# One SSD block instead of two, with its exponent sums, sample products, skip and mean squares moved

## The edit

The two blocks become one. EA is made tile by tile in the loop (sum_EA on PE, exp_EA on ACT), for all tiles but the first. The first prompt tile comes first and the sample tile second. The product with the sample states writes its two groups to two column groups of TensorE; the new sample states take samples b and b + 4 from two row groups of 32, one right after the other. The skip is added on PE, as a product with a diagonal matrix, into the bank Y; the products on POOL and the sums on DVE for it go. The mean squares are made with a constant matrix as weights and come out on all partitions; three of five tiles are done in the loop, and the spread is gone, with the root read from SBUF. The sample states are loaded in two halves and stored in pairs as they are finished.

```diff
-                dve.scalar_tensor_tensor(halves(c), halves(c), self.norm_w[:, k - 4:k - 3], both(net, 6), ALU.mult, ALU.mult).then_inc(self.normed, 1)
+                dve.scalar_tensor_tensor(halves(c), halves(c), self.norm_w[:, k - 4:k - 3], halves(net.rstd[:]), ALU.mult, ALU.mult).then_inc(self.normed, 1)
...
-    TILE = [4, 0, 1, 2, 3]
+    cum, per, DL = decays.cum_a, decays.per, decays.DL
+    TILE = [0, 4, 1, 2, 3]
+    PAST = {2: 0, 3: 2, 4: 3}
+    PROMPT = {0: 0, 2: 1, 3: 2, 4: 3}
+    PAIRS_AT = {8: (0, 0), 9: (0, 1), 10: (1, 0), 12: (1, 1), 13: (2, 0), 14: (2, 1), 16: (3, 0), 17: (3, 1)}
+    LEFT = [0, 4, 1, 5, 2, 6, 3, 7]
...
+        sb = lambda n, s, at=None: st.enter_context(net.buf(n, s, F32, at))
+        late = net.after_dense - 16384
+        btm, xdd_s, y_tok = sb("btm", [NS, NB, 2, P], late), sb("xdd_s", [NS, 1024], late + 8192), sb("y_tok", [P, 1024], late + 12288)[:, 0:512]
+        hs_s, hs_p = sb("hs_s", [P, NB, 1024]), sb("hs_p", [P, 1024])
...
+        xdt = sb("xdt", [P, 2, 1024], late - 8192)
+        xdd, L = sb("xdd", [P, 2, 1024]), sb("L", [P, 3, 4, P])
...
+                    sp.dma_start(hs_s[:, 4 * h:4 * h + 4], io["ssd_h0"][:, 4 * h:4 * h + 4]).then_inc(ssd_landed[h], 16)
+                net.load_ahead(sp, io["w_mix1"], 6)
+                for b in range(4):
+                    sp.wait_ge(kv_used, kv_no["s", b + 4, 1] + 1)
+                    net.store(sp, io["ssd_s_s"][:, b], hs_s[:, b])
+                    net.store(sp, io["ssd_s_s"][:, b + 4], hs_s[:, b + 4])
+                sp.wait_ge(kv_used, n_kv)
+                net.store(sp, io["ssd_s_p"], hs_p[:])
+                net.all_stored(sp)
+
...
+                def sum_EA(n, g):
+
...
+                    if g == 0:
+                        pe.wait_ge(b_kept, n + 1)
...
+                    for j in range(4):
+                        f = 512 * g + P * j
+                        mm = pe.matmul(net.ps[:, BCB, P * j:P * j + m], two_heads[:, f:f + P], cum[:, cols], start=True, stop=True)
+                    mm.then_inc(EA_sum, 1)
+
+                def from_sample_states():
+                    pe.wait_ge(cm_done, NB)
+                    for b in range(NB):
+                        if b % 4 == 0:
+                            pe.wait_ge(ssd_landed[b // 4], 16)
+                        for g in range(2):
+                            mm = pe.matmul(net.ps[64 * g:64 * g + 64, OFF, :], cm[:, b, g, :], hs_s[:, b, 512 * g:512 * g + 512],
+                                           start=(b == 0), stop=(b == NB - 1), skip_group_check=True)
+                    mm.then_inc(off_s_done, 1)
+
                 def from_state(n, g):
...
+                    if n == 1 and g == 0:
+                        pe.wait_ge(y_kept, 1)
+                    else:
+                        pe.wait_ge(off_used, 2 * (n - 1) + g)
                     if n > 1:
-                        pe.wait_ge(kv_used, kv_no["p", n - 1, g] + 1)
-                    else:
-                        pe.wait_ge(zeroed, 1)
+                        pe.wait_ge(kv_used, kv_no["p", PAST[n], g] + 1)
+                    rows = slice(64 * g, 64 * g + 64)
                     for j in range(4):
                         f = 512 * g + P * j
-                        mm = pe.matmul(net.ps[:, OFF, P * j:P * j + P], hs_p[:, f:f + P], xbc[:, 10 + g, cols], start=True, stop=True)
+                        if n == 1:
+                            mm = pe.transpose(net.ps[:, OFF, P * j:P * j + m], y_tok[rows, P * j:P * j + P], net.ident[rows, rows])
+                        else:
...
                 def new_state(no, key):
                     kind, i, g = key
                     if no >= 2:
-                        pe.wait_ge(kv_used, no - 1)
+                        pe.wait_ge(kv_used, no if kind == "s" and i < 4 else no - 1)
...
                     else:
-                        pe.wait_ge(btm_done, i + 1)
-                        pe.wait_ge(xdd_done, 2)
-                        lhs, rhs = btm[:, i, g, :], xdd_s[:, 512 * g:512 * g + 512]
+                        pe.wait_ge(btm_done, NB)
+                        pe.wait_ge(xdd_done, 4)
+                        rows = slice(32 * (i // 4), 32 * (i // 4) + 32)
+                        lhs, rhs = btm[rows, i, g, :], xdd_s[rows, 512 * g:512 * g + 512]
                     pe.matmul(net.ps[:, KV[no % 2], :], lhs, rhs, start=True, stop=True).then_inc(kv_done, 1)
+
+                def add_skip(n, g):
+                    cols, m = tok(TILE[n])
+                    if n or g:
+                        pe.wait_ge(y_summed, 2 * n + g)
+                    else:
+                        pe.wait_ge(skip_made, 1)
+                    for j in range(4):
+                        pe.matmul(net.ps[:, Y, P * j:P * j + m], skip[:, 4 * g + j, :], xbc[:, 4 * g + j, cols], start=(j == 0), stop=False,
+                                  skip_group_check=True)
+
+                def mean_square(n):
+
+                    cols, m = tok(TILE[n])
+                    pe.wait_ge(squared, 2 * n + 2)
...
+                    for j in range(8):
+                        mm = pe.matmul(out, net.inv_d.broadcast_to([P, P]), zt[:, j, cols], start=(j == 0 and n < 2), stop=(j == 7), skip_group_check=True)
+                    mm.then_inc(rms_done, 1)
 
...
+                        else:
+                            sum_EA(n + 1, 0)
+                    if n and q == 0:
+                        sum_EA(n, 1)
                     if n and q % 2:
                         from_state(n, g)
-                    if q % 2 == 0 and 2 * n + g:
-                        pe.wait_ge(y_summed, 2 * n + g)
+                    if q % 2 == 0:
+                        add_skip(n, g)
                     pe.wait_ge(mixed, s + 1)
                     for i in range(4):
                         hd = 4 * q + i
                         lo, at = 64 * (hd % 2), P * (hd % 8 // 2)
-                        mm = pe.matmul(net.ps[lo:lo + 64, Y, at:at + m], xdt[0:m, n % 2, 64 * hd:64 * hd + 64], L[0:m, s % 3, i, 0:m], start=True, stop=True)
+                        mm = pe.matmul(net.ps[lo:lo + 64, Y, at:at + m], xdt[0:m, n % 2, 64 * hd:64 * hd + 64], L[0:m, s % 3, i, 0:m],
...
                     for no, key in kv_at[s]:
                         new_state(no, key)
...
+                    if s == 3:
+                        from_sample_states()
+                    if s in (16, 17, 18):
+                        mean_square(s - 16)
+                mean_square(3)
+                mean_square(4)
...
+                def exp_EA(n, g):
+
+                    cols, m = tok(TILE[n])
+                    act.wait_ge(EA_sum, 2 * (n - 1) + g + 1)
+                    act.activation(cat[:, 4 * g:4 * g + 4, cols], split_free(net.bank(BCB), j=4, n=P)[:, :, 0:m], ACT.Exp).then_inc(EA_done, 1)
+
...
-                    if s % 2 and s >= 5:
-                        square((s - 5) // 2)
-                square(2 * TT - 2)
+                    if s == 4:
+                        act.wait_ge(off_s_done, 1)
+                        act.wait_ge(net.stored, gla_stored)
+                        act.activation(y_tok, net.bank(OFF), ACT.Copy).then_inc(y_kept, 1)
+                    if q == 3 and n + 1 < TT:
+                        exp_EA(n + 1, 0)
+                    elif q == 0 and n:
+                        exp_EA(n, 1)
...
                     if q % 2:
-                        if n:
+                        if n > 1:
                             pool.wait_ge(off_done, 2 * (n - 1) + q // 2 + 1)
                             decay(8 * (q // 2), hs_p[:, 512 * (q // 2):512 * (q // 2) + 512], TILE[n], 8).then_inc(hp_decayed, 1)
                         if n + 1 < TT:
                             leave(n + 1, q // 2)
-                    if b < NB and (s in (1, 2) or (n and q % 2 == 0)):
+                    if s == 4:
...
+                    if 5 <= s < 5 + NB:
+                        b = LEFT[s - 5]
...
-                        b += 1
-                    if q % 2 == 0:
-                        skip(s // 2)
-                        if s >= 4:
-                            gate(s // 2 - 2)
-                gate(2 * TT - 2)
+                    if q % 2 == 0 and s >= 2:
+                        gate(s // 2 - 1)
 
             @block.vector
             def _(dve):
-                link = Chain(dve, order)
-
                 def scale_xs(n, g):
                     _, m = tok(TILE[n])
                     dve.wait_ge(xs_turned, 2 * n + g + 1)
                     if n > 1:
                         dve.wait_ge(y_done, 4 * (n - 1))
-                    if n > 1:
                         dve.wait_ge(xdd_done, 2 * (n - 1))
...
-                        dve.wait_ge(off_done, 2 * (n - 1) + g + 1)
-                        link(dve.tensor_tensor(out, split_free(net.bank(OFF), j=4, n=P), out, ALU.mult))
-                    dve.wait_ge(y_done, 4 * n + 2 * g + 2)
-                    dve.tensor_tensor(out, y, out, ALU.add).then_inc(y_summed, 1)
```

(153 more changed lines are left out.)

101 lines of the change are left out of this document (19 added, 82 removed).

## What the kernel has to compute

```python
xbc = jax.nn.silu(xbc.astype(F32))
xs, bm, cm = split_cols(xbc, (SSD_INNER, SSD_GROUPS * SSD_STATE, SSD_GROUPS * SSD_STATE))
...
y, ssd_h = ssd_scan(xs * dt[..., None], log_decay, bm, cm, ssd_h0)
y = y + d_skip[:, None] * xs
y = rms_norm(y.reshape(B, T, SSD_INNER) * jax.nn.silu(z.astype(F32)), norm_w)
# in ssd_scan, for every chunk:
CB = jnp.einsum('bclgn,bcsgn->bgcls', Cc, Bc)
y_diag = jnp.einsum('bgcls,bgjcls,bcsgjp->bclgjp', CB, L, X)
states = jnp.einsum('bclgn,bgjcl,bclgjp->bcgjpn', Bc, decay_states, X)
y_off = jnp.einsum('bclgn,bcgjpn,bgjcl->bclgjp', Cc, prev, jnp.exp(A_cum))
```

## Baseline

| what | value |
|---|---|
| median time, three runs | 1926.63 us |
| profiled execution, its own time | 1935.67 us |
| span of its profile | 1933.5 us |
| TensorE (PE) busy in the span | 1829.9 us, 95% |
| VectorE (DVE), ScalarE (ACT), GpSimd (POOL) busy | 1011.5, 704.0, 378.0 us |
| first and second SSD block start | 1225.3, 1260.9 us |
| first matmul of the projection behind | 1384.07 us |

### Profiler output for the unedited kernel

How to read it: one execution, slowest core, us unless ns; L and a number is a source line. 1 busy time by engine, 2 the same in 40 slices (tenths; PEclk the granted TensorE clock), 3 DMA queues, 4 the chain that set the end, 5 groups by cost and what they waited for, 6 DMA issues and landing times. The chain is left out here.

```text
span 1933.5 us, 31650 instructions
## 1 busy us (share of the span) xinstructions
PE 1829.9 (95%) x13042; PEld 1677.5 (87%) x13042; DVE 1011.5 (52%) x1724; ACT 704.0 (36%) x1435; POOL 378.0 (20%) x534
## 2 busy tenths in 40 slices
PE   8997998988999999998999999899898999999997
PEld 8996656588999999998899998566797999999997
DVE  6572553346766665223755435255545766665224
ACT  4641443234533333213535432233324433333123
POOL 0110321013222221111110003065121222221110
PEclk9996999788999999998999999776798999999998
DMA  5210650021222222223112211300331222222221
GB/s 201 66 35 11 205 170 23 1 76 55 77 88 77 88 77 82 82 81 106 49 62 76 99 59 45 136 17 1 131 101 46 88 78 87 82 83 83 79 82 66
DMA packets 52050, 152.42 MB, mean 79 GB/s; under 512 B 7091, under 2 KB 18803, under 8 KB 51267
## 3 DMA queue, kind: packets, MB, share of 16 engines
q1 hardware_dynamic: 51906, 150.40, 24.4%
HBM read 138.12 MB, written 16.39 MB: 80 GB/s over the span
## 5 line engine op out<-in xcount | busy, mean ns | idle before, releaser
L769 PE MATMUL ps<-x_high,w_high 128*128 128x288 f32 x2288 | 690.8, 302 | 25.6 <-DVE x_low L1437 14.9
L770 PE MATMUL ps<-x_low,w_high 128*128 128x288 f32 x2288 | 681.8, 298 | 0.0
L771 PE MATMUL ps<-x_high,w_low 128*128 128x288 f32 x2288 | 679.6, 297 | 0.0
L769 PEld LDWEIGHTS ps<-x_high,w_high 128*128 128x128 f32 x2288 | 435.5, 190 | 34.7 <-DVE x_low L1437 21.6
L771 PEld LDWEIGHTS ps<-x_high,w_low 128*128 128x128 f32 x2288 | 437.4, 191 | 0.0
L770 PEld LDWEIGHTS ps<-x_low,w_high 128*128 128x128 f32 x2288 | 436.4, 191 | 0.3
L746 DVE TENSOR_TENSOR w_low<-w_raw_ahead,w_high 128x1024 fp32r<-128x1024 f32 (+1 forms) x128 | 154.2, 1206 | 224.8 <-ACT w_high L741 224.7
L741 ACT ACTIVATE w_high<-w_raw_ahead 128x1024 fp32r<-128x1024 f32 (+1 forms) x128 | 130.7, 1023 | 247.4 <-PE ps L771 220.7
L769 PE MATMUL ps<-g_high,w_high 128*128 128x288 f32 x704 | 209.0, 297 | 1.7 <-ACT ub L878 1.7
L770 PE MATMUL ps<-g_low,w_high 128*128 128x288 f32 x704 | 210.0, 298 | 0.0
L771 PE MATMUL ps<-g_high,w_low 128*128 128x288 f32 x704 | 209.2, 297 | 0.0
(11 more groups left out here) (424 smaller groups left out, 2618.5 us busy)
## 6 DMA issues: line engine op xcount, KB each, us to landing
w_raw_ahead<-in_w_up SPq DMA_DIRECT2D x44, 512.0 KB, 3.6
w_raw<-in_w_up SPq DMA_DIRECT2D x44, 512.0 KB, 3.6
w_raw_ahead<-in_w_odd SPq DMA_DIRECT2D x36, 512.0 KB, 3.3
w_raw<-in_w_even SPq DMA_DIRECT2D x19, 512.0 KB, 3.5
w_raw_ahead<-in_w_down SPq DMA_DIRECT2D x16, 512.0 KB, 3.5
w_raw<-in_w_down SPq DMA_DIRECT2D x16, 512.0 KB, 3.5
ptok<-in_cache_tok SPq DMA_DIRECT2D x32, 192.0 KB, 2.5
w_raw_ahead<-in_w_mix SPq DMA_DIRECT2D x16, 384.0 KB, 3.2
```

Source lines behind the costliest of these rows:

```text
L769: pe.matmul(out, self.high[:, s, at, :], high(k)[:, cols], start=(k == 0), stop=False)
L770: pe.matmul(out, self.high[:, s, at, :], low(k)[:, cols], start=False, stop=False)
L771: return pe.matmul(out, self.low[:, s, at, :], high(k)[:, cols], start=False, stop=(k == kt - 1))
```

## Expected

PE's own work and its clock were taken to bound the SSD stage. A net 21.5 us saved, plus 4 for the border and 1 for stores, less about 5 for new waits, gave about 22 us less: 1905 us, 8 in 10 within 1880 to 1925.

## Timing with the edit

The kernel now needs 0.65% less time.

The kernel went from 1927.96 us (median of 9 runs) to 1914.86 us (9 runs, 1909.99 to 1926.81). The ratio is 0.9935, with a 95% interval from 0.9912 to 0.9957: about 12.5 us, or 0.65%, faster. The profiled execution of the changed kernel took 1926.81 us, the slowest of its nine; its span is 1925.0 us.

What follows compares the result with a forecast made beforehand.

Steps and rivals of the forecast that it cites:

- two products that now run in two parts of the TensorE array at once: SSD stage: column groups halve the 15.4 us sample product, saving 7; row groups take 16 new sample states from 17 to 8.5.
- PE's own work bounds the stage: SSD stage: time goes by PE's work and the clock; work moved off DVE and POOL gives little back.
- The skip as diagonal products: SSD stage: ten diagonal products added on PE, costing 9 us.
- Two products with a past state that is zero: SSD stage: these two products are removed, saving 2 us.
- Mean squares: SSD tail: 13.4 us, with the spread, become about 9 at full clock and partly leave the tail, saving about 7.
- Exponent sums: SSD stage: the sums shrink and lose the serial wait for ACT, saving about 6 us.
- Borders and stores: SSD stage: the border between the blocks gives 4 us, stores spread over the loop 1 us.
- new waits: SSD stage: pairs needing both banks free, a start behind earlier stores and one Y bank take back about 5 us.
- The clock, named as the wide term: SSD loop: the widest uncertainty, as the same loop ran at half clock for long stretches; no size given.
- The rival: SSD loop: pair and Y-bank waits keep PE at 0.5 for three quarters, giving 1952 us; slower by over 0.5% had 0.07.

## Review

### Why the prediction was right, and which terms were not

The forecast was 22 us faster, 1905 us, within 1880 to 1925. It came out 12.5 us faster, 1914.86 us: the direction and the main mechanism held, the size was too large.

Three words are used below. The SSD stage lasts from the start of its (first) block to the first matmul of the projection behind it; the loop is its part with the 20 slots, and the tail is what comes behind the loop. The work of TensorE (PE) at full clock is its busy time multiplied by the granted clock, window by window of 1 us; it is an estimate from one trace of each kernel.

**The main cause: two products that now run in two parts of the TensorE array at once.** With these two groupings alone put into the kernel before (with the scaling and the slots that they need), the ratio was 0.9931 (0.9900 to 0.9962), against 0.9935 (0.9912 to 0.9957) for the whole change. With both taken out of the changed kernel the SSD stage took 158.2 us, against 158.8 before and 144.0 after. The prediction gave them 15.5 us (7 for the product with the sample states, 8.5 for the new sample states). PE's work in the stage, put at full clock, fell from 103.1 to 87.2 us with the groupings alone, by 15.9. The product went from 15.39 us at a mean clock of 0.90, about 13.9 at full clock, to 7.09 at full clock, and two new states took 1.13 us where one had taken 1.12. The Trainium skill, in "TensorEngine Tiling (Array Packing)", section Theoretical Speedup, gives up to a factor of two for a small dimension of 64 and up to four for 32. The trace agrees with two for the pairs of 32 rows, as only two of them are issued together. For the 64 columns it shows nearly two against the kernel before (13.9 to 7.09), and 1.7 with the order as the only difference: 12.29 us with neighbours in one column group, 7.09 in two, both at a clock of 1.00.

**That PE's own work bounds the stage: right for these products, not for every piece.** PE was busy 125.08 of 131.95 us in the new loop. But with the skip taken off PE again (products on GpSimd, sums on VectorE), PE had 9.3 us less work and the kernel took 1917.0 us, no less than with the skip on PE; the waits of new states for VectorE's sums went from 1.7 to 6.6 us, and PE idle from 15.2 to 21.0. Moving this work from one side to the other was nearly even.

**The skip as diagonal products, 9 us more: right as work.** The work differs by 9.3 us with and without. As busy time it is 16.7 us, since much of it ran at half clock.

**Two products with a past state that is zero, 2 us less: right.** Their rows, 1.92 and 1.16 us in the trace before, are gone.

**Mean squares, 7 us less: as PE's work, the step that failed.** These are their row and that of the spread in the trace before, and ahead of them the exponent sums and the product with the sample states (bounds, length, busy PE, PEld, DVE, ACT, POOL with their numbers of records, granted clock, DMA share, GB/s):

```profile
1226.84:1242.49 15.65, 15.65 (x33) 10.45 (x33) 0.00 (x0) 4.55 (x7) 0.94 (x7) 0.50 0.76 303
1242.49:1257.88 15.39, 15.39 (x33) 4.67 (x32) 0.00 (x0) 0.65 (x1) 0.00 (x0) 0.90 0.00 0
1362.26:1375.66 13.40, 13.39 (x81) 13.29 (x80) 2.17 (x4) 2.31 (x3) 0.00 (x0) 0.60 0.82 348
1377.14:1380.25 3.11, 3.11 (x12) 2.70 (x12) 0.00 (x0) 0.00 (x0) 0.00 (x0) 0.50 0.00 0
```

The mean squares cost PE 13.4 us behind the loop, at a mean clock of 0.60, and 3.1 for the spread, at 0.50; together that is about 9.6 us at full clock. The new form costs 13.1 us in all, at full clock about 9.1. With the old form put back alone, PE's work grew by only 1.0 us. The forecast set the old rows as they stood against the new ones at full clock, so that the clock was counted as a saving. The tail did get 9.7 us shorter, but three tiles' products (9.4 us) moved into a loop in which PE is nearly always busy. In time the part stays open: with the old form put back the kernel took 1924.28 us, a ratio of 0.9958 (0.9932 to 0.9984), which may be some 4 us slower than the changed kernel or not at all.

**Exponent sums, 6 us less: the same slip.** They ran for 15.7 us (1226.8 to 1242.5) at a clock of 0.50, which is 7.8 at full clock; the new ones are eight rows, 1.05 to 1.15 us each where the clock was full, 8 to 9 us. No work was saved. The shorter sample tile does not help: 64 columns take as long as 128 there (below).

**Borders and stores, 4 and 1 us less, against 5 more for new waits.** The border between the blocks is gone, but the first slots of the one block wait 4.4 us for xdt (the scaled tokens that VectorE makes), and PE stands idle for 8.35 us at the end in place of 3.82, with a reciprocal of 576 columns (3.75 us) in place of one of five columns (0.19 us). PE idle in the stage grew from 11.3 to 15.2 us. The prediction left the reciprocal out. What the stores gave, no run shows.

Put together: beside the groupings, the forecast had 6 us of saved PE work. On top of the groupings the rest in fact added 6.3 us of work (87.2 to 93.5), and without them 3.1 (103.1 to 106.2). The stage was 5.1 us longer with it (138.9 to 144.0), while the times show no difference.

**The clock, named as the wide term: it stayed.** Between 30 and 44 us of every one of these stages were lost to the lower clock, 44.3 before and 35.3 after. The stretches moved from trace to trace, and none of the runs separates how much of the 9 us is the change's doing. The rival, a loop kept at 0.5 for three quarters by new waits, did not come: the loop's mean clock is 0.72, against 0.71.

What stays open is the worth in time of each smaller part: each is of the order of the run-to-run spread. Nor do times and traces agree for every run: with the row groups alone undone nearly the whole gain was lost in time (ratio 0.9996, 0.9976 to 1.0015), while the stage grew by only 3.0 us in its trace.

### What to carry to other kernels

Where TensorE (PE) bounds a stage, look first for products that use half of its rows or columns, and issue two of them back to back in different groups: this alone gave as much as the whole change here. Before a row's duration is entered as a saving, put old and new at the same clock; a product that ran at half clock looks twice as dear as the one that replaces it. Work moved from idle engines onto a busy PE, or a tail moved into a PE-bound loop, has to be paid at PE's price, and the trace shows whether what it frees was on the path; with the skip, 9.3 us of PE's work, the two came out nearly even here.

### What the runs showed of the hardware that was not expected

**A product of 64 moving columns took as long as one of 128, when its weights are 128 wide.** From the timeline of the changed kernel, one exponent sum of the sample tile, one decay broadcast of the same tile, and one exponent sum of a prompt tile, all at a granted clock of 1.00:

```profile
1267.66 1.10 PE L2557 MATMUL ps<-cumA,two_heads 16*128 16x64 f32 x8
...
1270.10 0.67 PE L2519 MATMUL ps<-cumA,ident_t 16*64 16x64 f32 x8
...
1303.96 1.05 PE L2557 MATMUL ps<-cumA,two_heads 16*128 16x128 f32 x8
```

With 128 weight columns 64 moving columns take 1.10 us and 128 take 1.05; with 64 weight columns they take 0.67.

**A reciprocal is dear by element.** 576 columns took 3.75 us, 6.5 ns each, where a tensor-tensor operation on 512 columns took 0.69 us, 1.3 ns each: about five times. The Trainium skill, in "VectorE: DVE Perf Modes", section "First, the fixed hardware budget", says that the reciprocal goes by iterated division with a repeat count of 8. The trace shows it dearer, by about five times per column.

**The same code took two different times ahead of the change.** Nothing ahead of SSD differs between the kernels, yet the SSD stage began between 1220.4 and 1224.8 us in four of the experiments' traces and at 1225.3 in that of the kernel before, and between 1231.8 and 1234.8 in the other four. The granted clock from 200 to 400 us splits them in the same way, 0.91 in the first kind and 0.87 or 0.88 in the second. Here the kernel before, then the changed one, in that window:

```profile
200.00:400.00 200.00, 183.53 (x1411) 116.52 (x1409) 83.01 (x301) 75.06 (x227) 35.67 (x59) 0.91 0.29 90
```

```profile
200.00:400.00 200.00, 189.07 (x1398) 119.48 (x1397) 80.62 (x297) 72.01 (x216) 35.23 (x58) 0.88 0.28 89
```

This is some 10 us, near the size of the whole result. Behind the stage all nine traces take 547.4 to 549.6 us. So from one trace of each kernel the stage says more about the change than the total does.

**The clock fell behind a short wait, and also without one.** In the changed kernel's timeline of PE, four products of 128 columns took 1.05 us ahead of a wait of 0.69 us for VectorE, and 2.07 us behind it, so the clock had gone from 2.4 to 1.2 GHz:

```profile
1335.20 1.05 PE L2557 MATMUL ps<-cumA,two_heads 16*128 16x128 f32 x8
1336.95 2.07 PE L2609 MATMUL ps<-xbc,skip 128*128 128x128 f32 x8 [0.69 <-DVE cat L2806]
```

But the wait can't be named as the cause. Earlier in the same loop the granted clock went from 1.00 to 0.50 while PE was busy all the time, with no wait in the profile for the 18 us before (columns as above):

```profile
1265.00:1271.00 6.00, 6.00 (x55) 4.32 (x52) 0.42 (x1) 2.78 (x9) 1.98 (x3) 1.00 0.00 0
1271.00:1272.00 1.00, 1.00 (x10) 0.88 (x8) 0.00 (x0) 1.00 (x6) 0.00 (x0) 0.78 0.00 0
1272.76:1276.50 3.74, 3.74 (x19) 3.52 (x17) 1.25 (x4) 1.43 (x5) 3.34 (x3) 0.50 0.01 2
```

What made it fall, no run here shows.
